# Ending the last expert phase with the last tile kept on chip and the final scaling shared by ScalarE and GpSimd

**Profiler page.** One profiled execution on the slowest core, in us unless ns is written; L12 is line 12 of the kernel. 1 busy time (PEld: TensorE's weight loads), 2 busy tenths in 40 slices (PEclk: granted clock), 3 DMA queues, 4 the chain that ended last, 5 costly groups with the idle time before them and its releaser, 6 DMA issues. The chain is left out here.

```text
span 2036.1 us, 30156 instructions
## 1 busy us (share of the span) xinstructions
PE 1868.7 (92%) x10179; PEld 1531.6 (75%) x10179; DVE 1528.1 (75%) x1477; ACT 1245.3 (61%) x1468; POOL 415.3 (20%) x703
## 2 busy tenths in 40 slices
PE   4789999799999999999699989987999999999990
PEld 3678777678888888888598657666788888888880
DVE  8884221789999999999752466648899999999985
ACT  7544221367787877878521266534778777787772
POOL 5800000212222112212234000011121122122214
PEclk9989999799999999999799999998999999999995
DMA  4375100779999999999612110007899999999976
GB/s 108 49 98 170 52 1 1 280 270 380 387 385 381 378 383 381 384 389 376 217 54 62 43 52 1 1 19 277 312 366 372 385 385 388 395 389 396 390 300 258
DMA packets 137222, 504.63 MB, mean 248 GB/s; under 512 B 39666, under 2 KB 69682, under 8 KB 85938
## 3 DMA queue, kind: packets, MB, share of 16 engines
q1 hardware_dynamic: 115842, 468.73, 62.5%
q0 software_dynamic: 18432, 33.86, 4.4%
q10 hardware_dynamic: 2880, 1.12, 0.4%
HBM read 488.48 MB, written 47.32 MB: 263 GB/s over the span
## 5 line engine op out<-in xcount | busy, mean ns | idle before, releaser
L1797 DVE TENSOR_TENSOR moe_lo<-moe_raw,moe_hi 128x2048 fp32r<-128x2048 f32 x378 | 860.4, 2291 | 81.2 <-ACT moe_hi L1663 75.0
L1663 ACT CAST moe_hi<-moe_raw 128x2048 fp32r<-128x2048 f32 x374 | 712.4, 1916 | 127.8 <-PE moe_ps_g L2082 59.2
L2080 PE MATMUL moe_ps_y<-moe_hi,moe_h_hi 128*128 128x512 f32 x512 | 205.7, 402 | 3.8 <-DVE moe_h_lo L1924 3.8
L2080 PE MATMUL moe_ps_g<-moe_hi,moe_x_hi 128*128 128x512 f32 x512 | 206.1, 402 | 3.1 <-DVE moe_x_lo L1804 3.1
L2080 PE MATMUL moe_ps_u<-moe_hi,moe_x_hi 128*128 128x512 f32 x512 | 199.8, 390 | 3.0 <-DVE moe_lo L1797 3.0
L2082 PE MATMUL moe_ps_y<-moe_lo,moe_h_hi 128*128 128x512 f32 x512 | 201.0, 393 | 0.0
L2081 PE MATMUL moe_ps_y<-moe_hi,moe_h_lo 128*128 128x512 f32 x512 | 200.5, 392 | 0.0
L2082 PE MATMUL moe_ps_g<-moe_lo,moe_x_hi 128*128 128x512 f32 x512 | 200.0, 391 | 0.0
L2082 PE MATMUL moe_ps_u<-moe_lo,moe_x_hi 128*128 128x512 f32 x512 | 199.8, 390 | 0.0
L2081 PE MATMUL moe_ps_g<-moe_hi,moe_x_lo 128*128 128x512 f32 x512 | 199.7, 390 | 0.0
L2081 PE MATMUL moe_ps_u<-moe_hi,moe_x_lo 128*128 128x512 f32 x512 | 199.4, 389 | 0.0
(11 more groups left out here) (550 smaller groups left out, 3558.3 us busy)
## 6 DMA issues: line engine op xcount, KB each, us to landing
moe_raw<-moe_w_gate SPq DMA_DIRECT2D x128, 1024.0 KB, 7.9
moe_raw<-moe_w_up SPq DMA_DIRECT2D x128, 1024.0 KB, 9.1
moe_raw<-moe_w_down SPq DMA_DIRECT2D x128, 1024.0 KB, 8.5
mix_r<-ssm_w_glu SPq DMA_DIRECT2D x16, 512.0 KB, 8.1
prj_yc<-y_dram SPq DMA_DIRECT2D x8, 1024.0 KB, 6.8
moe_raw<-y_dram SPq DMA_DIRECT2D x8, 1024.0 KB, 11.5
xn_dram<-moe_work SPq DMA_DIRECT2D x12, 512.0 KB, 7.2
mix_r<-x SPq DMA_DIRECT2D x8, 512.0 KB, 5.7
```

The source lines that it names most:

```text
L1663: A.copy(hi[:, slot(number, k), :], raw[:, k, :]).then_inc(hi_done, 1)
L1797: V.tensor_tensor(lo[:, slot, :], raw[:, k, :], hi[:, slot, :].bitcast(F32), ALU.subtract).then_inc(lo_done, 1)
L2080: T.matmul(out, x_h, w_h, start=first, stop=False)
```

**Starting point.**

| What | Value |
|---|---|
| time, median of 3 runs | 2034.2 us |
| profiled execution, its time / its span | 2038.24 us / 2036.1 us |
| TensorE busy | 1868.7 us (92%) |
| VectorE busy | 1528.1 us (75%) |
| ScalarE busy | 1245.3 us (61%) |
| GpSimd busy | 415.3 us (20%) |
| granted TensorE clock, 1990 to 2036 us | 0.53 of full |
| DMA, 1990 to 2036 us | 0.70 busy, 282 GB/s |
| TensorE's only wait from 1940 to 1990 us | 1.9 us, for the low part of the hidden block |

**Task.**

```
# hier_moe(h): each token goes to experts e0, e1 with gates g0, g1
hid = silu(xblk @ w_gate[e]) * (xblk @ w_up[e])   # block of 128 tokens of one expert
y   = hid @ w_down[e]                             # 512 -> 1024
out[token] = g0 * y_of_e0 + g1 * y_of_e1
# trunk
h = h + hier_moe(rmsnorm(h, norm_ffn[layer]), ...)
return rmsnorm(h, norm_final)[:, N_META:]
```

**Modification.** In both expert phases, the last turn works in another order: first piece 0 of the last tile's gate product, then the down product of the tile before, then pieces 1 to 3 of gate and up, then the last hidden block and its down product; loads and splits follow this order, and the last two pieces of down go to raw buffers 4 and 5.

In the last layer, the last tile isn't scattered. Its rows are multiplied by their gates, split in two parts (y_hi, y_lo) and sent to the tokens by a product with a 0/1 matrix (to_token), into PSUM. Gates of its rows are set to zero elsewhere. The loads of pair rows wait for the scatter of the tile before the last alone. Second rows of tiles 2 to 7 and both rows of tiles 3 and 5 go through TensorE, with a diagonal matrix of gates in full float; VectorE adds what is left and the sum. The scaling of tiles 0 to 5 is done in two steps, by the root on ScalarE and by the weights on GpSimd; tiles 6 and 7 stay with VectorE. Both layers share one y_dram.

```diff
@@ SyncE
-            with sp.Fori(2, n_q) as e:
+            with sp.Fori(2, n_q - 1) as e:
                 load_of(range(4), e, e * 6)
                 load_of(range(4, 6), e - 1, e * 6 + 4)
...
+            with sp.Fori(n_q - 1, n_q) as e:
+                load_of((0,), e, e * 6)
+                load_of((4, 5), e - 1, e * 6 + 4)
+                load_of((1,), e, e * 6 + 1)
+                load_of((2, 3), e, e * 6 + 2)
+                load_of((4, 5), e, e * 6 + 7)
...
-            sp.wait_ge(y_free, n_q + 1)
             if not last_layer:
+                sp.wait_ge(y_free, n_q + 1)
                 project_sp(sp)
+            else:
+                sp.wait_ge(y_free, n_q)
...
+                    if i < BY_POOL:
+                        sp.wait_ge(fin_pool, i + 1)
+                    else:
+                        sp.wait_ge(fin_done, i - BY_POOL + 1)
@@ GpSimd
+                    if 1 <= i <= BY_POOL:
+                        pool.wait_ge(fin_mul, i)
...
+                        G_.tensor_tensor(h[:, i - 1, :], h[:, i - 1, :], gain[:, :], ALU.mult).then_inc(fin_pool, 1)
@@ ScalarE
+                for half in range(2):
+                    cols = slice(512 * half, 512 * (half + 1))
+                    A.mul(y_hi[:, cols], ps_y[:, cols], row_gate[:, 0:1]).then_inc(y_hi_done, 1)
                 for i in range(NT):
-                    act.wait_ge(h_new, 2 * (i + 1))
+                    act.wait_ge(sum_done, i + 1)
...
                     A.activation(xg[:, :], h[:, i, :], ACT.Square, accum_out=ss[:, i:i + 1]).then_inc(fin_sq, 1)
+                    if 1 <= i <= BY_POOL:
+                        act.wait_ge(fin_rstd, i)
+                        A.mul(h[:, i - 1, :], h[:, i - 1, :], rstd[:, i - 1:i]).then_inc(fin_mul, 1)
@@ VectorE
+            if last_layer:
+                dve.wait_ge(xg_in, n_q * 16)
...
+                V.tensor_tensor(to_token[:, :].rearrange("p (i m) -> p i m", m=P), ... ALU.is_equal).then_inc(to_token_set, 1)
             hidden_lo_part(n_q - 1)
+            split_lo(n_q * 6 + 1, 5, 1)
...
             if last_layer:
-                for i in range(NT - 2, NT):
+                for i in BOTH_ON_DVE:
+                    first_row(i)
+                    add_row(i, 1, h_new)
...
+                    V.scalar_tensor_tensor(y_lo[:, cols], ps_y[:, cols], row_gate[:, 0:1], y_hi[:, cols].bitcast(F32),
+                                           ALU.mult, ALU.subtract).then_inc(y_lo_done, 1)
+                first_row(2)
+                add_sum(0)
+                add_sum(1)
+                add_sum(2)
+                for i in range(3, NT):
+                    if i not in BOTH_ON_PE:
+                        first_row(i)
+                    add_sum(i)
+                for i in range(BY_POOL, NT):
                     final_scale(i)
@@ TensorE
-            gate_up(n_q - 1, lambda k: n_q * 6 - 6 + k, [k % 3 for k in range(4)])
-            down(n_q - 2, lambda k: n_q * 6 - 2 + k)
+            gate_up(n_q - 1, lambda k: n_q * 6 - 6, (0,), pieces=(0,))
+            pe.wait_ge(y_done, n_q - 2)
+            down(n_q - 2, lambda k: n_q * 6 - 5 + k)
+            gate_up(n_q - 1, lambda k: n_q * 6 - 4 + k, (None, 0, 1, 2), pieces=(1, 2, 3))
...
             transpose_hidden(n_q - 1)
             pe.wait_ge(y_done, n_q - 1)
             down(n_q - 1, lambda k: n_q * 6 + k, slots=(0, 1))
...
+            def row_products(i, k, first):
+                n = DIAGS.index((i, k))
+                for half in range(2):
+                    T.matmul(sum_bank(i, half), diag[:, n, :], yc[:, i % NB, k, 512 * half:512 * (half + 1)],
+                             start=first, stop=False)
...
+                    for y_part in (y_hi, y_lo):
+                        last = T.matmul(sum_bank(i, half), to_token[:, i * P:(i + 1) * P], y_part[:, cols],
+                                        start=(i in BOTH_ON_DVE and y_part is y_hi), stop=(y_part is y_lo))
+                last.then_inc(sum_mm, 1)
```

More of the change, by code:

```diff
@@ L1051, in projections @@
     sq = t["gain"]
-    y_pairs = t["y_dram0"]
+    y_pairs = t["y_dram"]
     w_q = t["w_q"][0].rearrange("(p c) f -> p c f", c=DC)
@@ L1307, in phase_moe @@
     h = t["h"]
-    xn_dram, y_dram = t[f"xn_dram{layer}"], t[f"y_dram{layer}"]
+    xn_dram, y_dram = t[f"xn_dram{layer}"], t["y_dram"]
     w_gate = t["moe_w_gate"][layer].rearrange("e (p c) f -> e p c f", c=DC)
@@ L1321, in phase_moe @@
         hi, lo = (sb(x, [P, 3, KC * F], F32R) for x in ("hi", "lo"))
+        work_at = -(-nc.sbuf_base // 32) * 32
         work = sb("work", [P, 5 * D])
@@ L1420, in phase_moe, with sum_bank @@
         yc = raw[:, :, :].rearrange("p k (c d) -> p k c d", c=2)
+        if last_layer:
+            late, late_gates = sb("late", [P, 2, NT]), sb("late_gates", [P, 2, NT])
+            late_gate, late_slot, late_tok = (sb(x, [P, NT]) for x in ("late_gate", "late_slot", "late_tok"))
+            last_no, late_row, row_gate = (sb(x, [P, 1]) for x in ("last_no", "late_row", "row_gate"))
+            tok0 = sb("tok0", [P, NT])
+            to_token, y_hi, y_lo = (nc.alloc_sbuf_tensor_at("moe1_" + x, [P, D], F32R, offset=work_at + 4 * D * q)
+                                    for q, x in enumerate(("to_token", "y_hi", "y_lo")))
+            diag = work[:, 3 * D:4 * D].rearrange("p (n m) -> p n m", m=P)
+            from_token = work[:, 4 * D:5 * D].rearrange("p (i m) -> p i m", m=P)
+            late_set, row_gate_mm, to_token_set, diag_set, y_hi_done, y_lo_done, sum_mm, sum_done = (
+                sem(x) for x in ("late_set", "row_gate_mm", "to_token_set", "diag_set", "y_hi_done", "y_lo_done",
+                                 "sum_mm", "sum_done"))
+        BOTH_ON_DVE = (0, 1)
+        BOTH_ON_PE = (3, 5)
+        BY_POOL = 6
+        if last_layer:
+            fin_mul, fin_pool = sem("fin_mul"), sem("fin_pool")
+        DIAGS = [(i, 1) for i in range(2, XT)] + [(i, 0) for i in BOTH_ON_PE]
+        def sum_bank(i, half):
+            if i % 3 == 2:
+                return (ps_g, ps_u)[half][:, :]
+            return (ps_xt, ps_y)[i % 3][:, 512 * half:512 * (half + 1)]
         EARLY = (2, 4, 6)
@@ L1489, in load_of @@
                                  src.rearrange("o p c f -> (o p) c f")).then_inc(raw_in[kk], 16)
-            with sp.Fori(2, n_q) as e:
+            with sp.Fori(2, n_q - 1) as e:
                 load_of(range(4), e, e * 6)
                 load_of(range(4, 6), e - 1, e * 6 + 4)
[L1494 to L1500, removed]
+            with sp.Fori(n_q - 1, n_q) as e:
[4 more added lines that the diff above has]
+                load_of((4, 5), e, e * 6 + 7)
             if last_layer:
+                sp.wait_ge(lo_done, n_q * 6)
                 sp.dma_start(gain[:, :], t["norm_final"].partition_broadcast(P)).then_inc(gain_in, 16)
@@ L1505, in _ @@
                 sp.dma_start(g_kv[:, :], t["norm_kv"].rearrange("(p c) -> p c", c=DC)).then_inc(wkv_in, 16)
-                sp.wait_ge(lo_done, n_q * 6 + (-2))
+                sp.wait_ge(lo_done, n_q * 6)
                 for n in range(W_KV):
                     sp.dma_start(t["w_raw"][:, n], kv_columns(t, n)).then_inc(wkv_in, 16)
-            sp.wait_ge(y_free, n_q + 1)
             if not last_layer:
+                sp.wait_ge(y_free, n_q + 1)
                 project_sp(sp)
+            else:
+                sp.wait_ge(y_free, n_q)
             for i in range(NT if last_layer else 0):
+                if i in (4, 5):
+                    sp.wait_ge(lo_done, n_q * 6 + (i - 3))
                 if i >= NB:
-                    sp.wait_ge(h_new, 2 * (i - NB + 1))
+                    sp.wait_ge(h_new, i - NB + 1)
                 sp.dma_start(yc[0:rows(i), i % NB],
@@ L1520, in _ @@
                 for i in range(NT):
-                    sp.wait_ge(fin_done, i + 1)
+                    if i < BY_POOL:
+                        sp.wait_ge(fin_pool, i + 1)
+                    else:
+                        sp.wait_ge(fin_done, i - BY_POOL + 1)
                     sp.dma_start(out[0, i * P:(i + 1) * P, :], h[:, i, :]).then_inc(out_done, 16)
@@ L1554, in constants @@
                     iota(thr[:, :], [[P, RT - 1]], P, 0)
+                    if last_layer:
+                        iota(tok0[:, :], [[P, NT]], 0, 0)
                 elif step == 2:
@@ L1626, in _ @@
                 scatter(e - 1, e * 2 + 2)
-            for last in range(3):
+            for last in range(2 if last_layer else 3):
                 pool.wait_ge(y_done, n_q + (last - 2))
@@ L1635, in _ @@
                     G_.tensor_tensor(r_i, s_i, mhalf[:, :], ALU.pow).then_inc(fin_rstd, 1)
+                    if 1 <= i <= BY_POOL:
+                        pool.wait_ge(fin_mul, i)
+                        if i == 1:
+                            pool.wait_ge(gain_in, 16)
+                        G_.tensor_tensor(h[:, i - 1, :], h[:, i - 1, :], gain[:, :], ALU.mult).then_inc(fin_pool, 1)
             else:
@@ L1657, in _, with split_hi @@
```

(180 more changed lines are left out.)

**Outcome.** New time over old: 1.0046, so close to no change.

| | before | after |
|---|---|---|
| time, median of 9 runs | 2035.21 us | 2043.62 us |
| ratio, 95% interval | | 1.0046 [1.0031, 1.0062] |
| profiled execution, its time / its span | 2038.24 / 2036.1 us | 2043.56 / 2041.7 us |
| first expert phase, last turn: low part of x to request for the pair rows | 36.46 us | 44.91 us |
| last expert phase: the same point to the end of the span | 76.50 us | 76.58 us |

The account below looks back on a forecast made before the run. Expert loop bound by TensorE, then a serial end chain: sum near 1998, roots to 2003, six GpSimd rounds, end 2027 to 2028 against 2030.9. Gain 3 to 4 us, first phase loses 1 to 2; predicted 2031.5 us, range 2024 to 2039.

Parts of the forecast that it names:

- In the first expert phase 1 to 2 us lost: First expert phase: the new order costs 1 to 2 us there, with nothing to pay it back.
- bare hidden block: Both expert phases: last gate and up products directly precede the hidden block; the 1.9 us wait grows by about 1 us.
- 1 us for splits: Both expert phases: another bubble of about a microsecond from splits in a new order.
- 3 to 4 us gained: End of the last phase: last scaling done at 2027 to 2028 us against 2030.9, 3 to 4 us gained.
- The GpSimd rounds: Last phase: six scalings go through GpSimd, in six rounds of 3.5 to 4.5 us.
- The request for the pair rows: Last phase: loads start near 1983 us instead of 1994.4, as only the tile before must have landed.
- The first sum: Last phase: first tile cannot be summed before the last down product and its split, near 1998 us.
- The first addition of a pair row: Last phase, after the early loads: first rows added near 1989 us.
- TensorE falling to its lower clock and staying there: Last phase, strongest way to slower: products take about 40 us instead of 20 and set the end, about 2040 us.
- the full-float products: Last phase, TensorE: 16 products of 128x512, 13 us in all, hidden behind the GpSimd rounds.

**Why the prediction was wrong.**

The prediction was 2031.5 us, 2024 to 2039, a small gain; the kernel takes 2043.6 us, 0.46% more.

**The main cause is the first expert phase, 8.45 us longer from VectorE's low part of x in the last turn, the last step that both orders share, to the request for the pair rows (44.91 against 36.46 us), by the order of ScalarE's queue.** With the order of before put back in that phase alone the stretch was 36.43 us and the kernel level with before (ratio 1.0003, 0.9971 to 1.0035). With two copies moved in ScalarE's queue and the new order kept, the stretch fell to 38.50 us.

- **"In the first expert phase 1 to 2 us lost": the step that failed, mis-sized by about 7 us.** It was summed on TensorE's path (1 us for the bare hidden block, 1 us for splits), and the queue that feeds it was not followed. ScalarE's copy of the result of the tile before the last stood in front of its split of piece 3, the second half of the up weights, and waited for a scatter; ScalarE was idle for 4.6 us and TensorE waited 3.1 us for that piece. The K/V weights of the attention that follows need piece 3's buffer and were asked for 10.2 us later; the copy of the last tile's result, ready at 985.9 us, stood behind their rounding until 989.2 us (3.3 us), and GpSimd's copy of the row indices for its scatter, beside VectorE's work on the same weights, took 2.44 us and not 0.32 us. TensorE's later end (3.1 us), the copy's place (3.2 us more than before) and GpSimd (2.1 us) make the 8.45 us.
- Neither place alone explains it. With the copy of the tile before the last moved behind the splits, TensorE ended 3.4 us sooner and the stretch was 42.9 us, as the last copy still stood behind the rounding. With the last copy moved ahead of the rounding it was 42.5 us, as TensorE ended 2.8 us later in that execution, with the clock down to 1.2 GHz behind the wait for piece 3. With both it was 38.5 us. The remaining 2 us lie in GpSimd's steps after the copy.
- **The bare hidden block was rightly seen and about rightly sized.** With both copies moved TensorE's last product ended 30.72 us into the stretch, and with the order of before put back 29.36 us, both at 2.4 GHz: 1.4 us. In the profiled run of the kernel before, part of that product ran at 1.2 GHz and it ended at 30.98 us.
- **"3 to 4 us gained" in the last phase: 76.58 against 76.50 us in the profiled runs,** and in five variants 0.3 to 4.3 us gained; executions with the same code there differ by 2 to 4 us. The sum itself ran short: two roots to about 2003, six rounds of 3.5 to 4.5 us, one root of 1.4 us and one scaling of 1.3 us give 2027 to 2033, not 2027 to 2028. The GpSimd rounds were sized right, 3.8 us each: from the first root step to the end of the last scaling it takes 26.5 to 26.8 us in every variant, 27.7 us before. The request for the pair rows came 24.2 us into the phase, 0.8 us behind the forecast.
- **The step that failed in the last phase is the start of the chain.** The first sum was put about 38.4 us after the low part of x; ScalarE's square of that sum begins at 43.6 us. The first addition of a pair row, put at 29.4 us, came at 33.4 us, since VectorE's queue has it behind the split of the last down piece. The last down product ended at 38.8 us: a 2.9 us wait for piece 3 is one part, and some 20 products at 0.43 us instead of 0.23 us, about 4 us, another. From the first square to the end of the span all six executions of the kernel after and its variants took 32.9 to 33.1 us (the kernel before 34.1 us), so the start decides.
- The pair rows can hold that start as well. With the copy of the tile before the last moved later, TensorE's last product ended at 31.4 us, but the pair rows were asked for 3.4 us later, TensorE waited 6.1 us for them, and the first square began at 43.4 us. In another execution with the same last phase that wait was 0.8 us, the square began at 39.2 us, and the phase took 72.2 us: the gain forecast is within reach, but no run shows it reliably. Why the pair rows' time differs so stays open.
- **TensorE falling to its lower clock and staying there, which was to give about 2040 us,** was half right. The clock fell after the wait, as feared, but was back at 2.4 GHz by 2000 us; the full-float products then took 0.86 us each, near the 0.81 us estimated, and do not stand on the chain that ended last. That 2040 us lies near the result is luck: the time went elsewhere.

How the end is bound shows in the chain of waits of the kernel after (start, length, what):

```profile
2011.06 1.05 ACT h L1797
2012.18 2.39 POOL h L1673
...
2016.51 2.34 POOL h L1673
2019.75 2.35 POOL h L1673
...
2031.18 2.31 POOL h L1673
```

From 2012 us to the last scaling the chain is GpSimd alone, 3.8 us a round ((2031.18 - 2012.18) / 5). Whoever shortens the work in front of it wins only what moves its first round.

The Trainium skill, page "PSUM — Partial Sum Buffer", section "Engine vs sequencer instructions", states that the queues of ScalarE, VectorE and GpSimd are strictly first in, first out. The trace agrees: the split of piece 3 starts 0.9 us after the copy that held it up for 4.6 us, although it needs nothing of it.

**What to carry to other kernels.**

When instructions of a queue are put in a new order, check for each what it waits for and who waits behind it: a copy that depends on a slow scatter belongs behind every split that TensorE needs next, unless what hangs on the copy is needed as soon, and a result on the way out belongs ahead of work on data that may be late. A wait can hide behind another in the same queue, so that mending one shows little: here TensorE's end came 3.4 us sooner and the end of the stretch only 2.0 us. A function that serves two phases has to be priced in both: a tail made for the last one is paid in the first, where its gain has no place.

**What the runs showed of the hardware.**

GpSimd's copy of one 128x1 column took 2.44 us in the kernel after, 0.18 us where VectorE was idle. It ended at 992.77 us, and the last of VectorE's four two-input operations on the weights at 992.73 us: it was held over the last two of them. In the kernel before such a copy was held over one (975.29 to 976.45 us, VectorE's operation until 976.41 us), and a second one there, which began near the end of VectorE's last operation, took 0.32 us. The Trainium skill, page "SBUF — State Buffer", section "SBUF: two separate sides", says that VectorE and GpSimd share a port pair as an exclusive lock: between an operation of VectorE with two SBUF inputs and one of GpSimd that reads SBUF, whichever starts first holds it for the whole instruction and the other is blocked. The trace agrees that the copy was blocked until an operation of VectorE ended, with these two ends 0.04 us apart.

A scatter of 128 rows took 9.3 us from issue to GpSimd's report while weight loads kept the DMA engines full (959.20 to 968.49 us, share 1.01), and 3.3 us at a share of 0.27 (993.19 to 996.50 us). That is why a wait for it is harmless at one place of the queue and costs 4.6 us at another.

After a wait of 2.9 us TensorE's clock was at 1.2 GHz in the last phase (0.50 of full from 1987 to 1993 us); after one of 3.1 us in the first it stayed at 2.4 GHz (1.00 from 974 to 978 us), and in a variant after one of 2.9 us at the same place it fell (0.76 from 974 to 978 us, 0.62 from 978 to 980 us). Such a wait cannot be priced with certainty from one trace.
